# State-space heads: one-pass decay broadcast and paired mask products

## The edit

The row of decays is kept as a rounded high word (rows 32 to 47 of `cshl`) and the remaining low word (rows 64 to 79); `hot` has a one in both rows of a head, so that one fp32r product adds both words on all partitions. The four products of two heads are issued in turns, one head then the other, after both masks are there; a head pair is therefore multiplied at steps 3, 5, ... and not head by head at steps 2, 3, 4, .... A third buffer for `mseg` takes the place of tile `xf`, which nothing used.

```diff
-    xf = fixed("xf", [P, 3, N])
+    cshl = fixed("cshl", [P, N], F32R)
+    hot = fixed("hot", [P, H_SSD], F32R)
+    mseg3 = fixed("mseg3", [P, 3 * P + NS])
...
-            names = [("acs", i)] * (i < H_SSD) + [("y", (i - 2) // 2)] * (i >= 2 and i % 2 == 0)
+            names = [("acs", i)] * (i < H_SSD) + [("y", (i - 3) // 2)] * (i >= 3 and i % 2)
...
+    def seg_slot(h):
+        return mseg[:, h % 3, :] if h % 3 < 2 else mseg3[:]
...
+        pool.memset(cshl[:].bitcast(F32), 0.0)
...
-                if h >= 2:
-                    if h % 2:
-                        take(pool, "y", (h - 2) // 2)
-                    else:
-                        pool.wait_ge(sem("y_even"), h // 2)
+                if h >= 3:
+                    take(pool, "y", (h - 3) // 2)
...
-            def ssd_y(h):
-                if h % 2 == 0:
-                    claim(pe, "y", h // 2)
-                to = side("y", h // 2)[(h % 2) * HD:(h % 2 + 1) * HD, :]
-                c = slice(h * HD, (h + 1) * HD)
-                m = mseg[:, h % 2, :]
-                pe.wait_ge(sem("mseg_ready"), h + 1)
-                pe.matmul(to[:, 0:P], xsn[:, 0, c], m[:, 0:P], start=True, stop=True)
-                pe.matmul(to[:, P:NP_], xsn[:, 0, c], m[:, P:NP_], start=True, stop=False)
-                pe.matmul(to[:, P:NP_], xsn[:, 1, c], m[:, NP_:3 * P], start=False, stop=True)
-                last = pe.matmul(to[:, NP_:N], xsn[0:NS, 2, c], m[0:NS, 3 * P:SEGW], start=True, stop=True)
-                last.then_inc(side_done("y", h // 2) if h % 2 else sem("y_even"), 1)
+            def ssd_y(j):
+                out = claim(pe, "y", j)
+                pe.wait_ge(sem("mseg_ready"), 2 * j + 2)
+                halves = [(out[e * HD:(e + 1) * HD, :], slice((2 * j + e) * HD, (2 * j + e + 1) * HD), seg_slot(2 * j + e))
+                          for e in range(2)]
+                for to, c, m in halves:
+                    pe.matmul(to[:, 0:P], xsn[:, 0, c], m[:, 0:P], start=True, stop=True)
+                for to, c, m in halves:
+                    pe.matmul(to[:, P:NP_], xsn[:, 0, c], m[:, P:NP_], start=True, stop=False)
+                for to, c, m in halves:
+                    pe.matmul(to[:, P:NP_], xsn[:, 1, c], m[:, NP_:3 * P], start=False, stop=True)
+                for to, c, m in halves:
+                    last = pe.matmul(to[:, NP_:N], xsn[0:NS, 2, c], m[0:NS, 3 * P:SEGW], start=True, stop=True)
+                last.then_inc(side_done("y", j), 1)
...
-                        pe.matmul(to[:, 0:N], one_row(SR, 32 + i), sc48[SR, CS, :], start=True, stop=True)\
+                        pe.wait_ge(sem("cshl_ready"), 2)
+                        pe.matmul(to[:, 0:N], hot[:, i:i + 1].to_broadcast([P, P]), cshl[:], start=True, stop=True)\
                             .then_inc(side_done("acs", i), 1)
-                    if i >= 2:
-                        ssd_y(i - 2)
+                    if i >= 3 and i % 2:
+                        ssd_y((i - 3) // 2)
...
+        dve.tensor_tensor(hot[:], ident[:, 32:48], ident[:, 64:80], ALU.add)
...
+                    dve.wait_ge(sem("tables_ready"), 1)
+                    dve.tensor_copy(cshl[SR, :], cs[SR, :]).then_inc(sem("cshl_ready"), 1)
+                    dve.wait_ge(sem("cshl_ready"), 1)
+                    dve.tensor_tensor(cshl[64:80, :], cs[SR, :], cshl[SR, :].bitcast(F32), ALU.subtract)\
+                        .then_inc(sem("cshl_ready"), 1)
```

More of the change, by code:

```diff
@@ L721, in _ @@
                     copied(pool, "cb", 1)
-                if h >= 2:
-                    if h % 2:
-                        take(pool, "y", (h - 2) // 2)
-                    else:
-                        pool.wait_ge(sem("y_even"), h // 2)
+                if h >= 3:
+                    take(pool, "y", (h - 3) // 2)
                 for n, cs in ((P, slice(0, 3 * P)), (NS, slice(3 * P, SEGW))):
-                    m = pool.tensor_tensor(mseg[0:n, h % 2, cs], lseg[0:n, h % 2, cs], cbm[0:n, h // 8, cs], ALU.mult)
+                    m = pool.tensor_tensor(seg_slot(h)[0:n, cs], lseg[0:n, h % 2, cs], cbm[0:n, h // 8, cs], ALU.mult)
                 m.then_inc(sem("mseg_ready"), 1)
```

## The computation

```python
acs = jnp.cumsum((dt * a).reshape(b, nc, chunk, h).transpose(0, 3, 1, 2), axis=-1)
seg = acs[..., :, None] - acs[..., None, :]
lmat = jnp.where(tri, jnp.exp(jnp.where(tri, seg, 0.0)), 0.0)
scores = jnp.einsum('bclhn,bcshn->bhcls', ch, bh) * lmat
y_diag = jnp.einsum('bhcls,bcshp->bclhp', scores, xdt)
```

## Where the time went without the edit

| what | value |
|---|---|
| median of 3 runs | 2301.88 us (2301.08 to 2307.9) |
| the profiled execution, time | 2312.79 us |
| the profiled execution, span | 2311.6 us |
| TensorE busy | 2246.5 us (97%) |
| VectorE busy | 1194.2 us (52%) |
| ScalarE busy | 820.8 us (36%) |
| GpSimd busy | 162.5 us (7%) |
| decay broadcast L1032, records on TensorE | 32, first at 1255.6 us, last at 1312.1 us |
| mask product L859, records on TensorE | 32, first at 1264.0 us, last at 1318.1 us |
| TensorE's one listed wait from 1255 to 1320 us | 4.0 us, L782 for VectorE's `xn_lo` of L1843, ahead of the first output tile |

### Its profile

How to read it: one execution, slowest core, us unless ns; L and a number is a source line. 1 busy time by engine, 2 the same in 40 slices (tenths; PEclk the granted TensorE clock), 3 DMA queues, 4 the chain that set the end, 5 groups by cost and what they waited for, 6 DMA issues and landing times.

```text
span 2311.6 us, 41864 instructions
## 1 busy us (share of the span) xinstructions
PE 2246.5 (97%) x17002; PEld 2178.0 (94%) x17002; DVE 1194.2 (52%) x1542; ACT 820.8 (36%) x798; POOL 162.5 (7%) x223
## 2 busy tenths in 40 slices
PE   6999999999999999999999999899999999999998
PEld 6999999999999999988877879899999999999998
DVE  5545445554455557556454557455544555445554
ACT  5333333333333343344353334433333333333333
POOL 2410000000000131000001401000000000000022
PEclk8999999999999999999999999999999999999999
DMA  7665666656666566757974364665566665666552
GB/s 192 172 165 158 166 167 164 163 158 171 163 165 162 151 173 184 205 152 211 277 224 136 96 187 144 175 164 163 157 170 164 164 163 160 167 164 167 155 161 85
DMA packets 696131, 386.51 MB, mean 167 GB/s; under 512 B 18217, under 2 KB 677837, under 8 KB 695193
## 3 DMA queue, kind: packets, MB, share of 16 engines
q1 hardware_dynamic: 691528, 378.79, 59.5%
q0 software_dynamic: 4112, 5.94, 1.0%
q10 hardware_dynamic: 384, 0.30, 0.0%
HBM read 373.86 MB, written 11.13 MB: 167 GB/s over the span
## 4 chain that ended last, share of the span: by engine, by line
PE 88%; DVE 4%; SPq 3%; ACT 2%; issue 2%; DMA 2%; ACTq 0%; POOL 0%; DVEq 0%; POOLq 0%
PE bank L782 28%; PE bank L784 27%; PE bank L783 27%; SPq L471 2%; DVE wlo L1500 1%; PE bank L807 1%; SPq L470 1%; PE bank L1060 1%; ACT whi L1185 1%; DMA vpages<-cache_v 1%; PE bank L1032 0%; PE bank L977 0%; DMA xnat<-x_prompt 0%; PE bank L1149 0%; PE bank L1067 0%
## 5 line engine op out<-in xcount | busy, mean ns | idle before, releaser
L782 PE MATMUL bank<-xn_hi,whi 128*128 128x288 f32 x3536 | 1059.2, 300 | 28.0 <-DVE wlo L1500 10.9
L783 PE MATMUL bank<-xn_hi,wlo 128*128 128x288 f32 x3536 | 1050.2, 297 | 0.0
L784 PE MATMUL bank<-xn_lo,whi 128*128 128x288 f32 x3536 | 1046.6, 296 | 0.0
L1500 DVE TENSOR_TENSOR wlo<-wraw,whi 128x2048 fp32r<-128x2048 f32 (+3 forms) x341 | 726.5, 2131 | 399.8 <-ACT whi L1185 399.5
L1185 ACT CAST whi<-wraw 128x2048 fp32r<-128x2048 f32 (+3 forms) x341 | 605.0, 1775 | 755.1 <-PE bank L784 748.7
L782 PEld LDWEIGHTS bank<-xn_hi,whi 128*128 128x128 f32 x3536 | 669.9, 189 | 39.6 <-issue 19.6
L784 PEld LDWEIGHTS bank<-xn_lo,whi 128*128 128x128 f32 x3536 | 672.8, 190 | 0.0
L783 PEld LDWEIGHTS bank<-xn_hi,wlo 128*128 128x128 f32 x3536 | 671.1, 190 | 0.1
L782 PE MATMUL bank<-h_hi,whi 128*128 128x288 f32 x1376 | 407.3, 296 | 0.0
L783 PE MATMUL bank<-h_hi,wlo 128*128 128x288 f32 x1376 | 406.6, 296 | 0.0
L784 PE MATMUL bank<-h_lo,whi 128*128 128x288 f32 x1376 | 406.5, 295 | 0.0
(11 more groups left out here) (347 smaller groups left out, 1179.4 us busy)
## 6 DMA issues: line engine op xcount, KB each, us to landing
wraw<-ffn_w_gate SPq DMA_DIRECT2D x86, 1024.0 KB, 5.9
wraw<-ffn_w_up SPq DMA_DIRECT2D x86, 1024.0 KB, 5.9
wraw<-ffn_w_down SPq DMA_DIRECT2D x64, 960.0 KB, 5.6
wraw<-w_in SPq DMA_DIRECT2D x40, 1024.0 KB, 6.7
wraw<-ffn_w_down SPq DMA_DIRECT2D x32, 832.0 KB, 5.2
kpage<-cache_k SPq DMA_DIRECT2D x64, 256.0 KB, 3.1
vpages<-cache_v SPq DMA_DIRECT2D x64, 256.0 KB, 4.0
wraw<-w_out SPq DMA_DIRECT2D x64, 256.0 KB, 3.1
```

What stands on the lines that cost most here:

```text
L782: pe.matmul(out, hi, rhs_hi, start=k == 0, stop=False)
L783: pe.matmul(out, lo, rhs_hi, start=False, stop=False)
L784: return pe.matmul(out, hi, rhs_lo, start=False, stop=k == nk - 1)
L1500: dve.tensor_tensor(tile_ap(wlo, s, nk), tile_ap(wraw, (base + j) % LOADS, nk), tile_ap(whi, s, nk).bitcast(F32), ALU.subtract).then_inc(s ...
```

## Timing with the edit

The edit saved 0.78% of the run time.

The changed kernel takes 2289.16 us (median of 5 runs, 2285.62 to 2290.7); the kernel before takes 2302.36 us beside it (2301.08 to 2307.9). The ratio is 0.9922, with a 95% interval of 0.9904 to 0.994: faster by 0.78%, or 18.0 us of 2302.36 (13.8 to 22.1). The two medians are only 13.2 us apart, a quotient of 0.9943; the kernel before scatters, and its 18 runs in the first experiments had a median of 2306.3 us (2300.91 to 2313.93), against which 2289.16 us is 0.9926. So the 18.0 us rest on the ratio, and its interval is the size to keep in mind.

A forecast was written before the change was run, and what follows sets the result against it. The prediction took TensorE to bound the state-space heads before, VectorE and ScalarE after. About 9.5 us behind the first output tile and some 1.3 us ahead of it summed to 10.8 us saved: 2291.3 us, range 2286.0 to 2296.5 us.

The forecast's parts named there:

- the account of what the change adds: Added fills and copies: said to be short and to lie beside the input projection, with no time given.
- the period of the heads: Two state-space heads and an output tile: 5.3 to 5.4 us instead of 6.80, saving 1.4 to 1.5 us each.
- an in-order loop of VectorE and ScalarE: In the state-space heads: these engines become the limit once TensorE needs only 4.9 us for a pair.
- Its three terms: Even mask to end of weight words 3.76 us, odd mask 0.89 us, addition of the pair's result about half a microsecond.
- six and a half: Head pairs behind the first output tile: some six and a half, each saving 1.4 to 1.5 us.
- the 9.5 us forecast: Saving behind the first output tile, over all head pairs there: about 9.5 us.
- TensorE bounded the stretch: State-space heads before the change: two heads and an output tile every 6.80 us without a listed wait between them.
- forecast 0.25: Decay broadcast on TensorE: 0.25 us as one single-pass product instead of 0.68, 0.43 us less a head.
- forecast 1.0: Products of two heads on TensorE: halves side by side take about 1.0 us instead of 2.06.
- The rival, halves that do not run side by side: Paired products stay at 2.06 us, only broadcasts shrink, time stays at 2297 us; chance 0.15 for within 0.3%.
- Ahead of that tile: Before the first output tile, where TensorE waits 4.0 us: only the earlier third broadcast counts, some 1.3 us.

The follow-up runs named there:

- the first experiments: Follow-up runs beside the kernel before, such as the new tiles, fills and copies made but their work unused: ratio 0.9977, 2300.06 us.

## Review

### Why the prediction was partly right

**The main cause.** The change took 18.0 us off by the ratio (0.9922, 0.9904 to 0.994), and the traces show two places. 12.5 us came out of the stretch of the state-space heads (77.13 to 64.59 us, from the transposition of `x` to the multiplication by the decays), where TensorE's period for two heads and an output tile fell from 6.80 to 4.69 us, as each broadcast takes 0.23 us instead of 0.68 and the products of two heads 1.04 us instead of 2.06. Nearly 5 us came from the down-projections of both feed-forward blocks, which the change does not touch: the new tiles are together 576 bytes smaller than the unused one they replaced, so the hidden words (`h_hi` and `h_lo`, which these products read) moved from byte 32 to byte 96 of a 128-byte line, and the mean interval between product starts in the trace fell from 133.32 to 132.15 ns. Over 4,122 intervals that is 4.8 us. The second half of the output projection went the other way (132.23 to 133.31 ns over 383 intervals, 0.4 us lost). 12.5 + 4.8 - 0.4 = 16.9 us, within the interval of 13.8 to 22.1 us.

**The step that failed: the account of what the change adds.** The prediction counted the added fills and copies, called them short, and left out that the new tiles move every tile behind them. With the new tiles, fills and copies made but none of the work saved, the kernel already had ratio 0.9977 (0.9967 to 0.9987). With nothing changed in the kernel before but the unused tile, 64 bytes smaller, it had 0.9978 (0.9964 to 0.9992) and the same pace of 132.15 ns; with that tile 512 bytes smaller the pace stayed at 133.32 ns. The ratio of this last run, 0.9987 (0.997 to 1.0003), is too wide to tell the two moves apart by time; the traces show that the place within the line sets the pace, and the 4.8 us are the sum of it. A forecast of 10.8 us lacked this term; the 18.0 us of the ratio lie beyond the 15.9 us to which its range reached, while the median itself, 2289.16 us, lies inside the range. (The median known then, 2301.88 us, less 10.8 is 2291.1 us, not the 2291.3 us forecast; this changes nothing.)

**A term mis-sized: the period of the heads.** The prediction made an in-order loop of VectorE and ScalarE the new limit, at 5.3 to 5.4 us. Its three terms, 0.89, 3.76 and half a microsecond, add up to 5.15 us, and it gave no row for the rest. The loop exists, but closes in 4.90 us, because the terms were full durations, while starts follow closer than that: the odd mask and the addition of the pair's result take 0.81 and 0.43 us from start to start, and 1.14 us lie between the start of the low words and the next mask. TensorE ran at its own 4.69 us on its lead and waited for the loop only 0.7 us near the end, so four of the five full periods saved 2.1 us each instead of 1.4 to 1.5. The number of periods was wrong the other way: six and a half were forecast, and there are five, which fell from 33.95 to 23.64 us, with 0.6 us more from the last heads. That behind the first output tile 10.9 us came out near the 9.5 us forecast is thus in part luck, as two misses offset each other. With ScalarE's rounding of the next weights put ahead of the even head's exponential, the masks' period became 4.70 us and TensorE no longer waited for them, which shows the loop; without the first output tile the stretch fell by a further 1.0 us.

**What held.** In the kernel before TensorE bounded the stretch, as said. The broadcast fell from 0.68 to 0.23 us (forecast 0.25), and the pair's products from 2.06 to 1.04 us (forecast 1.0). The output tile became shorter too, 3.18 us instead of 3.39, which was not forecast. With the paired products alone, the broadcast left in float32, the ratio was 0.9946 and the pair took 1.04 us; with the one-pass broadcast alone, the masks multiplied head by head, it was 0.9955. The Trainium skill's "TensorE: Matmul & The Clock Gate", Part 3 on packing small matmuls, says that small products placed on different 32 x 32 tiles of the array run concurrently, and that the partition at which an output starts, in strips of 32, picks the tile's columns. This trace agrees for two halves of 64 partitions, with eight products in the time of four. The rival, halves that do not run side by side, fell.

**Less than forecast in one place, more in another.** The one-pass broadcast alone saved only 4.2 us of the stretch, because a new wait of 0.28 us for the bank came in six times, and by it the second broadcast of a pair took 0.67 us from start to start, as long as before. With the products paired this wait is gone from the list of waits, so the two parts save more together than singly: without the first output tile, 13.1 us against 4.8 + 6.9 us. Ahead of that tile the forecast was 1.3 us; the tile started 2.2 us earlier, and why it was more was not traced. The tile then took 0.55 us longer, which is not shown to come from the change, as told below.

### What to carry to other kernels

A forecast for an edit that resizes a tile has to ask what lies behind that tile: here 1.2 ns off each of 4,122 products made 4.8 us, more than a quarter of the change. To time a small change, run the kernel before with only the memory moves of the change, and subtract that. For a loop across engines, add up the intervals from start to start in a timeline, not the durations, and undo the halves of a change one by one: here one half uncovered a wait for a bank that the whole did not have.

### What the runs showed of the hardware

In these runs the pace of a rounded 288-column product depends on where its moving operand starts within 128 bytes. At bytes 0 (the block inputs `xn_hi` and `xn_lo`, 133.29 ns at the higher clock) and 32 (the feed-forward blocks' hidden words before, 133.32 ns) it is slower than at byte 96 (the hidden words after, 132.15 ns). With nothing but the unused tile 64 bytes smaller the hidden words are at byte 96 and take 132.15 ns; with it 512 bytes smaller they are at byte 32 and take 133.32 ns. The words that the output projection's second half reads (`m_hi` and `m_lo`, the gated outputs) fit in: they lie at byte 64 before and with 512 bytes moved (132.23 ns in both), and at byte 0 after and with 64 bytes moved (133.31 and 133.34 ns). The places follow from the sizes of the allocations, and the weight words keep theirs in every run; why the lower half of the line is slower was not tried.

The first output tile behind TensorE's long wait starts at the lower of its two clocks (1.2 and 2.4 GHz), and how long it stays there varies. Before, behind a wait of 4.0 us, the tile took 5.31 us at a granted clock of 0.59 (1.2 GHz throughout would be 0.50); after, behind 6.0 us, it took 5.86 us at 0.51. But the longer wait is not shown to be the cause: behind the same wait of 4.0 us the tile took 4.76 us with the new tiles made and not used, 4.88 us with the unused tile 64 bytes smaller, and 5.94 us with it 512 bytes smaller, at 0.52; behind 6.0 us with the rounding put first it took 5.46 us. So up to a microsecond of a stretch of 70 us can be this tile alone. The tile before and with 512 bytes moved (busy us of each engine, granted clock, DMA share, GB/s):

```profile
1272.50:1277.80 5.30, 5.28 (x24) 5.16 (x24) 3.16 (x5) 2.34 (x4) 2.22 (x2) 0.59 0.51 151
```

```profile
1266.00:1272.00 6.00, 5.95 (x25) 5.80 (x25) 3.19 (x5) 2.37 (x4) 2.22 (x2) 0.52 0.55 160
```

The changed kernel in the same columns: the wait, the tile, the rest of the stretch:

```profile
1258.30:1264.30 6.00, 0.00 (x0) 0.00 (x1) 2.50 (x6) 5.79 (x8) 2.36 (x4) 0.63 0.48 167
1264.30:1270.20 5.90, 5.87 (x25) 5.90 (x25) 3.17 (x5) 2.35 (x4) 2.22 (x2) 0.51 0.49 142
1270.20:1300.90 30.70, 30.01 (x272) 27.14 (x272) 21.50 (x52) 13.76 (x29) 19.45 (x22) 1.00 0.52 146
```
